# Two fused attention layers: products moved into the attention steps, output projections in row halves

### What does this kernel compute?

```python
# even block: h + even_mixer(rmsnorm(h)), then the feed-forward block
qa, ka, va, qd, kd, vd = split_cols(h @ w_in, (512, 512, 512, 512, 512, 512))
o_a = moba_attention(...)    # 8 heads of 64: 512 tokens are 2 blocks, so it is causal attention with a bias
o_b = diff_attention(...)    # 4 heads, two softmaxes each of 64 columns, values of 128, rmsnorm of each head
return concatenate([o_a, o_b]) @ w_out          # 1024 x 1024

# odd block: h + odd_mixer(rmsnorm(h)), then the feed-forward block
qc, kc, vc, cq, ckv, kr = split_cols(h @ w_in, (512, 512, 512, 256, 128, 64))
o_c = dilated_attention(qc, kc, vc)              # 8 heads of 64
q   = rmsnorm(cq) @ w_uq                         # 4 heads of 128 + 64 (the 64 are rotated)
kv  = rmsnorm(ckv) @ w_ukv                       # 4 heads of 128 (keys) + 128 (values)
o_d = mla_attention(q, kv, rope(kr))             # 4 heads, values of 128
return concatenate([o_c, o_d]) @ w_out          # 1024 x 1024

# feed-forward blocks: (gelu(conv3(h @ w_g)) * (h @ w_u)) @ w_down; the last block ends in rmsnorm(x) * g
```

### What was edited?

The loops over units are unrolled. At the head of every attention step TensorE gets up to six passes of other products (`fill`), ahead of the step's transposes and scores. All of them go to one PSUM bank, bank 7, and their first pass waits until the result before it in that bank is read (`spare`). In the even block these are the q and k products of the moba heads (units 0 to 8), the turn of the four diff tiles (unit 9) and the first half of the rows of the output projection (units 10 to 15). In the odd block they are the rotations and products of mla (the 8 dilated units), the turn of the four dilated tiles (unit 24) and the first half of the rows of the output projection (units 25 to 27). VectorE or ScalarE reads bank 7 in its own program after its part of the next unit's scores. The second half of the rows follows the attentions, and its result is added to the residual on its own. The last column of the last product is made in two halves of 256 tokens, and the final norm works on those halves, with the sums of squares per token in four columns; the output goes out in 8 transfers, as before, each of two tiles by 256 tokens.

```diff
-          ("eqk", 8, 0), ("ev", 4, 0), ("eout", 4, 0), ("ffn1", FT, 0), ("down1", 16, 1),
+          ("eqk", 4, 0), ("ev", 4, 0), ("mq", 4, 0), ("eout", 4, 0), ("ffn1", FT, 0), ("down1", 16, 1),
           ("oqk", 6, 0), ("ov", 2, 0), ("mla", 2, 0), ("oout", 4, 0), ("ffn2", FT, 0), ("down2", 16, 1)]
 MAIN, DOWNS = _in
+
+
+UNITS = [(kind, n, u) for kind, pairs in (("diff", 4), ("moba", 4), ("dil", 4), ("mla", 2)) for n in range(pairs)
+         for u in range(2)]
+MOBA, DIL, MLA = 8, 16, 24
+
+
+SPARE = {}
+for _use in ([("mq", t) for t in range(8)] + [("eturn", t) for t in range(4)] + [("eout", t) for t in range(8)]
+             + [("rot", 0), ("uq", 4), ("uq", 5), ("rot", 1), ("rot", 2)] + [("uq", j) for j in range(4)]
+             + [("uk", j) for j in range(4)] + [("uv", b) for b in range(4)]
+             + [("oturn", t) for t in range(4)] + [("oout", t) for t in range(8)]):
+    SPARE[_use] = len(SPARE)
+TURN_BANK = (4, 5, 7, 6)
+OUT_BANK = (2, 3, 0, 1, 4, 5, 6, 7)
 
 
 COLS = {}
...
                 n0 = BASE[name]
-                for i in repeat(pe, 4):
+
+                def column(i, j):
+
+                    pe.wait_ge(sem(read), i * 2 + (n * (KT + 2) + j + 1))
+                    for c in range(2):
+                        pe.wait_ge(sem(x_ready), n * FT + (c + 1) * HALF)
+                        products(bank[j][:, :], weights(c, 0, HALF, P), x[c * HALF:(c + 1) * HALF],
+                                 start=c == 0, stop=c == 1, arrive=(i * 4, n0 + 2 * j + c, 3))\
+                            .then_inc(sem(ready), 1)
+
+                for i in repeat(pe, 4 if n < 2 else 3):
                     for j in range(2):
-                        pe.wait_ge(sem(read), i * 2 + (n * (KT + 2) + j + 1))
-                        for c in range(2):
-                            pe.wait_ge(sem(x_ready), n * FT + (c + 1) * HALF)
-                            products(bank[j][:, :], weights(c, 0, HALF, P), x[c * HALF:(c + 1) * HALF],
-                                     start=c == 0, stop=c == 1, arrive=(i * 4, n0 + 2 * j + c, 3))\
-                                .then_inc(sem(ready), 1)
-
...
+            def last_column(chunk0, x, ready, read):
+
+                def half(h, c, ks, **kw):
+
+                    w = weights(c, 0, HALF, P)
+                    xs = [(a[:, token_halves[h]], b[:, token_halves[h]]) for a, b in x[c * HALF:(c + 1) * HALF]]
+                    return products(bank[1 + h][:, 0:2 * P], w[ks], xs[ks], **kw)
+
+                def sums(h):
+
+                    pe.wait_ge(sem("square_added"), KT * 6 - 1)
+                    pe.wait_ge(sem("x_squared"), KT * 6 + h)
+                    for b in (2 * h, 2 * h + 1):
+                        pe.matmul(bank[3][:, b:b + 1], tmpb[:, 0, b * P:(b + 1) * P], ones[:, 0:1],
+                                  start=True, stop=False)
+                        last = pe.matmul(bank[3][:, b:b + 1], tmpa[:, 1, b * P:(b + 1) * P], ones[:, 0:1],
+                                         start=False, stop=True)
+                    last.then_inc(sem("sums_ready"), 1)
+
+                def spread(h):
+
+                    pe.wait_ge(sem("rstd_ready"), 7 + h)
+                    for b in range(2):
+                        factor = last_rstd[:, 2 * h + b:2 * h + b + 1].to_broadcast([P, P])
+                        last = pe.matmul(bank[4 + h][:, b * P:(b + 1) * P], factor, ident, start=True, stop=True)
+                    last.then_inc(sem("last_spread"), 1)
+
+                every = slice(0, HALF)
+                pe.wait_ge(sem(read), 2 * (KT + 2) + KT)
+                half(0, 0, every, stop=False, arrive=(0, chunk0, 3))
+                half(0, 1, every, start=False, arrive=(0, chunk0 + 1, 3)).then_inc(sem(ready), 1)
+                half(1, 0, every, stop=False)
+                sums(0)
+                half(1, 1, slice(0, 4), start=False, stop=False)
+                spread(0)
+                half(1, 1, slice(4, HALF), start=False).then_inc(sem(ready), 1)
+                sums(1)
+                spread(1)
...
+            def attend(first, end):
+
+                for b in range(NB):
+                    scores(first, b)
+                fill(first, 0)
+                for g in range(first, end):
                     for b in range(NB):
-                        last = pe.transpose(bank[2 + t % 6][:, b * P:(b + 1) * P], yt[:, b, t * P:(t + 1) * P], ident)
-                    last.then_inc(sem("turned"), 1)
-
-            def attend(*kinds):
-
-
-                if kinds[0][0] == "diff":
-                    for name, n in (("s_ready", 8), ("s_read", 8), ("pt_even", 1), ("pt_odd", 1), ("pv_done", 2),
-                                    ("t_ready", 4), ("y_read", 2)):
-                        credit(name, n)
-
-                def scores(unit, b):
-                    kind, u0, i, u = unit
-                    n = (b + 1) * P
-                    q = slice(b * P, n)
+                        if (g, b) != (first, 0):
+                            fill(g, b)
+                        transposes(g, b)
+                        if g + 1 < end:
+                            scores(g + 1, b)
+                        if b:
+                            values(g, b - 1)
+                    values(g, NB - 1)
+
+            def spare(use):
+
+                if SPARE[use]:
+                    pe.wait_ge(sem("spare_read"), SPARE[use])
+                return bank[7][:, :]
+
+            def turn(target, t):
+
+                for b in range(NB):
+                    last = pe.transpose(target[:, b * P:(b + 1) * P], yt[:, b, t * P:(t + 1) * P], ident)
+                return last
...
+            def moba_product(t, k):
+
+                target = spare(("mq", t)) if k == 0 else bank[7][:, :]
+                if t % 2 == 0 and k % 2 == 0:
+                    piece(0, BASE["mq"] + t // 2, k // 2)
+                last = products(target, weights(t // 2 % 2, t % 2)[k:k + 1], acts(xh, xl)[k:k + 1], start=k == 0,
+                                stop=k == KT - 1)
+                if k == KT - 1:
+                    last.then_inc(sem("spare_ready"), 1)
+
+            def out_product(name, half, t, k, target):
+
+                n = 2 * half + t // 4
+                if t % 4 == 0:
+                    piece(0, BASE[name] + n, k)
+                w = slice(k * S + t % 4 * P, k * S + (t % 4 + 1) * P)
+                h, l = YS[name, half]
+                return products(target, [(wh[:, n % 2, w], wl[:, n % 2, w])], [(h[k], l[k])], start=k == 0, stop=k == 3)
+
+            def first_half(name, t, k):
+
+                last = out_product(name, 0, t, k, spare((name, t)) if k == 0 else bank[7][:, :])
+                if k == 3:
+                    last.then_inc(sem("spare_ready"), 1)
+
+            def rotate(n):
+
+                pe.matmul(spare(("rot", n)), small_rot, qk[:, 11 + n, :], start=True, stop=True)\
+                  .then_inc(sem("spare_ready"), 1)
+
+            def mla_query(j, k):
+
+                if j == 4 and k == 0:
+                    pe.wait_ge(sem("cl_ready"), 3)
+                    chunk(0, BASE["mla"])
+                last = products(spare(("uq", j)) if k == 0 else bank[7][:, :], weights(0, j, 2, 6 * P)[k:k + 1],
+                                [(ch[k], cl[k])], start=k == 0, stop=k == 1)
+                if k:
+                    last.then_inc(sem("spare_ready"), 1)
+
+            def mla_key(j):
+
+                if j == 0:
+                    chunk(0, BASE["mla"] + 1)
+                products(spare(("uk", j)), weights(1, j, 1), [(ch[2], cl[2])]).then_inc(sem("spare_ready"), 1)
+
+            def mla_value(b):
+
+                tokens = slice(b * P, (b + 1) * P)
+                products(spare(("uv", b)), [(ch[2][:, tokens], cl[2][:, tokens])],
+                         [(wh[:, 1, 4 * P:8 * P], wl[:, 1, 4 * P:8 * P])]).then_inc(sem("spare_ready"), 1)
+
+            def fill(g, b):
+
+                if g < 7:
+                    moba_product(g, 2 * b)
+                    moba_product(g, 2 * b + 1)
+                elif g < 9:
+                    moba_product(7, 4 * (g - 7) + b)
+                elif g == 9:
+                    target = spare(("eturn", b))
+                    pe.wait_ge(sem("y_token"), b + 1)
+                    turn(target, 4 + b).then_inc(sem("spare_ready"), 1)
+                elif g < DIL:
+                    first_half("eout", g - 10, b)
+                elif g < MLA:
+                    at = 4 * (g - DIL) + b
+                    if at in (0, 5, 6):
+                        rotate((0, 5, 6).index(at))
+                    elif at < 5:
+                        mla_query(4 + (at - 1) // 2, (at - 1) % 2)
+                    elif at < 15:
+                        mla_query((at - 7) // 2, (at - 7) % 2)
+                    elif at < 19:
+                        mla_key(at - 15)
+                    elif at < 23:
+                        mla_value(at - 19)
+                elif g == MLA:
```

(281 more changed lines are left out.)

421 lines of the change are left out of this document (169 added, 252 removed).

### Where does the old version spend its time?

One profiled execution on the slowest core, in us unless ns is written; L12 is line 12 of the kernel. 1 busy time (PEld: TensorE's weight loads), 2 busy tenths in 40 slices (PEclk: granted clock), 3 DMA queues, 4 the chain that ended last, 5 costly groups with the idle time before them and its releaser, 6 DMA issues.

```text
span 2287.5 us, 28298 instructions
## 1 busy us (share of the span) xinstructions
PE 2231.9 (98%) x10138; PEld 1811.3 (79%) x10138; DVE 856.5 (37%) x1286; ACT 814.8 (36%) x1095; POOL 1012.7 (44%) x846
## 2 busy tenths in 40 slices
PE   8999999999999999999988999999998999999997
PEld 6777878888888888888767888888886778888885
DVE  6434667533441111231166533322224445332212
ACT  4235665422232322231244343332223534333321
POOL 5431245645554445554511454445544125444452
PEclk9999999999999999999999999999999999999998
DMA  5222122322222222232220222223232112322222
GB/s 182 76 75 72 40 92 74 113 107 93 93 92 101 101 92 86 91 117 92 101 60 23 74 92 97 105 75 101 100 119 93 28 49 95 106 92 92 86 97 75
DMA packets 33279, 202.83 MB, mean 89 GB/s; under 512 B 3964, under 2 KB 4220, under 8 KB 14780
## 3 DMA queue, kind: packets, MB, share of 16 engines
q1 hardware_dynamic: 30508, 192.94, 24.4%
q0 software_dynamic: 2704, 8.97, 1.4%
HBM read 199.74 MB, written 2.15 MB: 88 GB/s over the span
## 4 chain that ended last, share of the span: by engine, by line
PE 94%; DVE 4%; ACT 1%; issue 1%; DMA 0%; DVEq 0%; SPq 0%; ACTq 0%; PEldq 0%
PE bank L313 27%; PE bank L315 27%; PE bank L314 27%; PE bank L511 3%; PE bank L488 2%; PE bank L498 1%; PE bank L636 1%; PE bank L624 1%; PE bank L650 1%; DVE pool_a L1723 1%; PE bank L484 1%; DVE temp_b L1533 0%; PE bank L483 0%; PE bank L582 0%; PE bank L536 0%
## 5 line engine op out<-in xcount | busy, mean ns | idle before, releaser
L853 POOL TENSOR_TENSOR w_low<-raw,w_high 128x512 fp32r<-128x512 f32 (+2 forms) x768 | 962.8, 1285 | 1107.2 <-ACT w_high L973 1107.2
L313 PE MATMUL bank<-x_low,w_high 128*128 128x512 f32 x1728 | 676.7, 392 | 10.8 <-DVE x_low L1529 9.6
L315 PE MATMUL bank<-x_high,w_low 128*128 128x512 f32 x1728 | 673.1, 390 | 0.0
L314 PE MATMUL bank<-x_high,w_high 128*128 128x512 f32 x1728 | 673.0, 389 | 0.0
L973 ACT ACTIVATE w_high<-raw 128x2048 fp32r<-128x2048 f32 (+1 forms) x192 | 344.6, 1795 | 649.2 <-PE bank L315 649.2
L313 PEld LDWEIGHTS bank<-x_low,w_high 128*128 128x128 f32 x1728 | 324.8, 188 | 80.9 <-POOL w_low L923 9.6
L314 PEld LDWEIGHTS bank<-x_high,w_high 128*128 128x128 f32 x1728 | 324.9, 188 | 68.5 <-issue 1.4
L315 PEld LDWEIGHTS bank<-x_high,w_low 128*128 128x128 f32 x1728 | 324.8, 188 | 67.9
L313 PE MATMUL bank<-act_low,w_high 128*128 128x512 f32 x528 | 205.4, 389 | 0.0
L314 PE MATMUL bank<-act_high,w_high 128*128 128x512 f32 x528 | 205.4, 389 | 0.0
L315 PE MATMUL bank<-act_high,w_low 128*128 128x512 f32 x528 | 205.4, 389 | 0.0
(11 more groups left out here) (242 smaller groups left out, 2444.8 us busy)
## 6 DMA issues: line engine op xcount, KB each, us to landing
raw<-wmain SPq DMA_DIRECT2D x144, 1024.0 KB, 4.8
raw<-wdown SPq DMA_DIRECT2D x48, 704.0 KB, 4.1
bias<-distance_table POOLq DMA_DIRECT2D x28, 256.0 KB, 3.5
raw<-wmain SPq DMA_DIRECT2D x4, 512.0 KB, 8.7
x_residual<-x SPq DMA_DIRECT2D x4, 512.0 KB, 7.6
out<-qk SPq DMA_DIRECT2D x8, 256.0 KB, 2.2
matrices<-mats SPq DMA_DIRECT2D x1, 512.0 KB, 12.1
r_blocks<-rg POOLq DMA_DIRECT2D x1, 512.0 KB, 6.5
```

Of the source, the lines that this page charges most:

```text
L313: pe.matmul(target, sh, ml, start=start and k == 0, stop=False)
L314: pe.matmul(target, sh, mh, start=False, stop=False)
L315: last = pe.matmul(target, sl, mh, start=False, stop=stop and k == n - 1)
L853: pool.tensor_tensor(wl[:, c, part], raw[:, c, part], wh[:, c, part].bitcast(F32), ALU.subtract).then_inc(low_ready, 1)
```

### How fast was the old version?

| | |
|---|---|
| time, median of 3 (lowest to highest) | 2284.95 us (2283.56 to 2285.98) |
| the profiled execution's own time | 2289.18 us |
| its span | 2287.5 us |
| TensorE busy | 2231.9 us, 98% of the span |
| VectorE, ScalarE, GpSimd busy | 856.5, 814.8, 1012.7 us |
| mean granted TensorE clock | 0.992 |
| chain that ended last, by engine | TensorE 94%, VectorE 4%, ScalarE 1%, issue 1% |
| TensorE without work, 1120 to 1260 us (even block, attentions to projection) | 17.0 us of 140 |
| TensorE without work, 1720 to 1860 us (the same of the odd block) | 9.4 us of 140 |
| TensorE without work, 2260 to 2280 us (last column and final norm) | 7.8 us of 20 |

### What was predicted before the run?

The prediction took TensorE to bound the kernel, with only its pauses able to change the time: 2285 - 15 - 5 (pauses filled) - 7 (tail) + 52 (bank 7 waits) = 2310 us, 8 times in 10 between 2274 and 2332.

### Faster or slower?

Slower: a run takes 2.2% more time than it did.

| | before | changed |
|---|---|---|
| time, median (lowest to highest) | 2284.26 us (2283.36 to 2285.98) | 2332.67 us (2327.72 to 2344.69) |
| ratio to before | | 1.0215, 95% interval 1.0199 to 1.0231 |
| span of the profiled execution | 2287.5 us | 2330.3 us |
| TensorE busy | 2231.9 us | 2249.3 us |
| TensorE without work (span less busy) | 55.6 us | 81.0 us |

The change makes the kernel 48.4 us slower. Lines of the changed kernel's page: the span, TensorE's row, and the granted clock in 40 slices (58.3 us each, tenths of full speed).

What follows compares the result with a forecast made beforehand.

Steps and rivals of the forecast that it cites:

- 20 us that the filled products take away: Attentions: filling TensorE's pauses removes 15 us in the even block and perhaps 5 of 9.4 in the odd block.
- 52 that the waits for bank 7 add: Attention steps: added waits for bank 7 come to about 60 us, taken as 52 since partly they swallow other waits.
- 7 that the tail gives: After the last product: 17.3 us fall by 7, as the 3.36 reciprocal becomes tiny and half the outputs move ahead.
- the mechanism: Bank 7 is read after shift, exponential and hand-offs, 2.2 us; a result followed by another costs about 1.3 to 2.1.
- 16 waits and 29 us: Dilated units: a result is followed by another 16 times, some 29 us where there was no pause.
- The two units that turn result tiles through bank 7: Units 9 and 24: a second pass, about 3 us a step, 11 each; unit 9 waits near 3 for the diff norm.
- The units behind them: Late units of the attentions: some 6 us come from the residual additions.
- the clock taken as unchanged: Whole kernel: the sum of 2310 us assumes that the clock does not change.
- something that fewer pauses would give back: Faster case, 2263 us: granted clock goes from 0.92 to 1.00, giving back 5; chance of faster by over 0.2%: 0.17.
- The rival: Rival in the experiments: filled steps cost time by themselves, through dearer weight loads and issue; waits only move. No chance given.

### Why the direction was right and the size was not

The prediction was 2310 us (2274 to 2332), clearly slower. The kernel took 2332.7, just outside. It added up TensorE's rest alone: 20 us that the filled products take away, 52 that the waits for bank 7 add, 7 that the tail gives, together 25 more.

**The main cause, shown.** The changed kernel puts the products into the attention steps through a single PSUM bank, and ScalarE and VectorE read that bank only after their part of the next unit's scores. TensorE's program waits for that read before the next product, so it stands still while the shift (bias and maximum, VectorE), the exponential (ScalarE) and the read run one after the other: in one step followed in the timeline, they took from 1798.38 to 1800.17 us, and TensorE had been idle for 1.64 us when it went on at 1800.22. With nothing changed but the place of the read, ahead of that work, the kernel took 2284.8 us instead of 2332.7, and before it was 2284.3: all of the loss. Turned round in the 8 dilated units alone, the order gave 21.5 us of it.

**Right: the mechanism, and nearly the sizes of its waits.** The prediction priced a step at shift, exponential and a read of the bank, less the value products of the step. In the dilated units that made 16 waits and 29 us. (Its 2.2 us less 0.2 to 0.4 are 1.8 to 2.0 a step, not the 1.3 to 2.1 that it names; the sum goes by 1.8.) The trace shows 16 waits of 0.8 to 1.7 us there, 22.4 in all or 1.4 each (12.0 + 3.8 + 1.6 + 1.6 for the copies, 2.3 + 1.1 for the rotations). The read is 0.58 us and not 0.70, and the hand-offs between engines add up to 0.2 and not 0.4 (in the step followed, 0.19 from scores to shift, 0.03 to the exponential, -0.09 to the read, 0.05 to TensorE). The two units that turn result tiles through bank 7 were put at 11 us each and 3 more for a wait behind the norm of the diff heads; measured are 10.0 in the even one, with that wait of 2.8 in it, and 8.7 in the odd one. The units behind them, which make the first half of the output projection, were put at 6 and waited 3.0. That is 44 us of waits, forecast as 60; less the rests that went, the two attention stages rest 25.0 us more (-2.8 and +27.8), forecast as 32.

**Right: the tail after the last product**, 17.3 to 10.6 us, forecast as minus 7. Left out: the last column, in halves of 256 columns, takes 2.2 us longer. Its passes start 0.12 us apart and not at half of 0.227, which makes 0.8 of it, and most of the rest is norm work that TensorE now does between them.

**Wrong: "the clock taken as unchanged".** This is the step that failed. TensorE's rest grew by 25.4 us, but the time grew by 43 in the traces. The other 17.4 us are busy time. Up to the last product TensorE was at half clock for 58.8 us, where it had been for 20.8. By an estimate the 38 us more, busy for 0.73 of them as in the longest such stretch, cost 38 x 0.73 / 2 = 14 us; with 2.2 of the last column, about 1 us is left without a name. From 1199 us on, when TensorE had just rested for 3.1 and 2.8 us and went on to rest 2.2 to 2.4 us in each of three turn steps, the granted clock was 0.51 for 28 us. The pauses there so cost more than their length. With the read put first in that one unit, 3.2 us of waits went, the stretch at half clock shrank to 10 us, and the even block ended 7.2 us earlier; the kernel's median fell by 9.8 us, the span of its trace by 6.0. With it put first everywhere the busy time fell from 2249.3 back to 2231.7. The prediction did name the clock, but only as something that fewer pauses would give back. The Trainium skill, page "TensorE: Matmul & The Clock Gate", section "Part 1: The HAM clock gate", says that the clock follows how busy TensorE has been recently. The trace agrees in part: 1.2 GHz was held at 73% busy (20.54 of 28 us) and 2.4 GHz at 99.7% (19.93 of 20), but 2.4 GHz was held at 71% too (14.19 of 20, from 1800 to 1820 us).

**Wrong: nothing was foreseen outside the attentions.** The two feed-forward blocks behind them took 5.3 and 8.0 us more (2.2 of the latter are the last column). With the projection's rows in halves the first four tiles of the residual finish at once, and VectorE and ScalarE need 2.75 us a tile from there, and 4.53 for the sixth. TensorE waited 3.7 us at each block for the sixth addition, though it writes only banks that are free after the fourth. Behind each pause the clock fell for a moment (0.72 from 1304 to 1310 us), and with the wait lowered to four additions it did not (1.00). On top of the turned order, the lowered wait gained another 7.9 us (2284.8 to 2276.9).

**Luck.** The rest that was forecast, 25 us, is nearly the 25.4 measured, but because two misses cancel: the attention stages rest 7 us less than forecast, and the feed-forward blocks rest 7.4 us that nobody had foreseen.

**The rival** was that the interleaved, unrolled products are dear in themselves. It is refuted: with both waits mended they all stay, and the kernel takes 2276.9 us, 0.3% less than before. TensorE is busy for 2228.1 us then, against 2231.9 before; a better clock is worth some 5 us there (10.4 us at half clock against 20.8, an estimate), and even without that TensorE would be busy only about 1 us longer than before.

**What stays open.** What the turned order gave beyond the waits is put down to the clock by the busy times and by the run with one unit. In the odd block, with the order turned in its dilated units alone, 17.3 us of rest and 5.4 us of busy time went; that the 5.4 are all clock was not isolated. The ratio of the run with the feed-forward wait alone (1.0196, 1.0176 to 1.0215) doesn't by itself tell it from the changed kernel. Each kernel has one trace, and where the clock falls differs from kernel to kernel even in units whose program is the same, so a sum of half-clock time is good to some us only.

### What carries over to other kernels?

Filling another engine's gaps through one buffer pays only if the reader gets to that buffer early: put the read of what is finished ahead of work that still waits for inputs, and check every step in which the buffer is used again at once. On a kernel in which TensorE is busy 98% of the time, price a new pause above its length, since a row of pauses (here of 2.2 to 3.1 us), or a single one of 3.7 us, can also halve the clock of the work behind it. When a stage is reordered, look at the wait counts of the stage behind it: a count that was free in the old order can bind in the new one.

### What was not expected of the hardware?

- With pauses of 2.2 to 3.1 us and TensorE busy for 73% of a 28 us stretch, the granted clock was 0.51; from 1800 to 1820 us, busy 14.19 of 20 us with pauses of at most 1.7 us, it was 1.00. Neither the share nor the sum of rest alone tells which stretch falls.
- The same changed kernel's four executions had mean clocks of 0.979 to 0.989 and spans of 2342.7 to 2325.8 us, in that order: its spread goes with the clock. Those four spread by 17 us, and 18 executions of the kernel before by 7.7 (2280.86 to 2288.53).
- VectorE's additions of two SBUF tiles got slower while GpSimd made low weights, in both kernels (0.68 and 1.77 us in the one before); in the changed one the rows are these. GpSimd is idle at the first, and works from 1301.04 to 1306.91 us, over the second:

```profile
1299.34 0.68 DVE L1634 TENSOR_TENSOR temp_b<-temp_b,temp_a 128x512 f32<-128x512 f32 x1
...
1302.80 1.75 DVE L1634 TENSOR_TENSOR temp_b<-temp_b,temp_a 128x512 f32<-128x512 f32 x1
```

  The Trainium skill, page "SBUF — State Buffer", section "SBUF: two separate sides", has this as a port pair that the two engines share, held for a whole instruction; 0.68 against 1.75 us agrees.
